# VectorE makes the low parts of all v tiles in the second expert product; GpSimd there only sends the gathers

## The edit

GpSimd's `v_lo_part` goes away, and VectorE's `low_v` now takes every tile, with one signal in place of two. Tile 1 gets a place of its own, after `low_w(0)`; later odd tiles come in the loop at `low_v(j + URING)`, where even ones were. GpSimd keeps its wait for the end of the first product and then only sends gathers.

```diff
-        v_lo_even = sig("v_lo_even", NK // 2)
-        v_lo_odd = sig("v_lo_odd", NK // 2)
+        v_lo_ready = sig("v_lo_ready", NK)
...
-            pr.need(v_lo_odd if j % 2 else v_lo_even, j // 2 + 1)
+            pr.need(v_lo_ready, j + 1)
...
-                def v_lo_part(j):
-
-                    if j % 2:
-                        pool.wait_ge(v_hi_ready.sem, layer * v_hi_ready.per_layer + j + 1)
-                        pr.mark(nc.gpsimd.tensor_tensor(v_lo[:, j % VRING], v_tile(j), v_hi[:, j % VRING].bitcast(F32),
-                                                        ALU.subtract), v_lo_odd)
-
-                v_lo_part(1)
                 gather_u(SLOTS - 1)
-                v_lo_part(3)
                 pool.wait_ge(a_full.sem, layer * a_full.per_layer + NK)
                 sent = 0
                 for j in range(1, NK):
-                    if j + URING < NK:
-                        v_lo_part(j + URING)
...
                 def low_v(j):
 
-                    if j % 2 == 0:
-                        dve.wait_ge(v_hi_ready.sem, layer * v_hi_ready.per_layer + j + 1)
-                        pr.mark(nc.vector.tensor_tensor(v_lo[:, j % VRING], v_tile(j), v_hi[:, j % VRING].bitcast(F32),
-                                                        ALU.subtract), v_lo_even)
+                    dve.wait_ge(v_hi_ready.sem, layer * v_hi_ready.per_layer + j + 1)
+                    pr.mark(nc.vector.tensor_tensor(v_lo[:, j % VRING], v_tile(j), v_hi[:, j % VRING].bitcast(F32),
+                                                    ALU.subtract), v_lo_ready)
...
                 low_w(0)
+                low_v(1)
                 weights_first(2)
```

More of the change, by code:

```diff
@@ L520, in _ @@
                 if layer > 0:
-                    sp.wait_ge(v_lo_even.sem, layer * v_lo_even.per_layer)
-                    sp.wait_ge(v_lo_odd.sem, layer * v_lo_odd.per_layer)
+                    sp.wait_ge(v_lo_ready.sem, layer * v_lo_ready.per_layer)
                 load_panel(0)
```

## The computation

```python
act = jax.nn.gelu(jnp.einsum('thkd,td->thk', u[idx], xb).astype(jnp.float32), approximate=False)
return jnp.einsum('thk,thkd->td', (gate * act).astype(xb.dtype), v[idx])
```

## The kernel as it stood

| | before |
|---|---|
| median of three runs | 3295.42 us (3294.73 to 3295.57) |
| span of the profiled execution | 3293.9 us |
| TensorE (PE) busy over the span | 3230.2 us, 98% |
| VectorE (DVE) busy | 2485.1 us, 75% |
| GpSimd (POOL) busy | 1946.2 us, 59% |
| PE busy in 1200 to 1600 us (second product, first layer) | 100.0 us of each 100 us, granted clock 1.00 |
| DVE busy in the four 100 us stretches of it | 88.4 to 89.5 us |
| PE's waits for `w_lo` (line 1961), both layers | 2.9 us, 2 times |

### One profiled run, no edit

The page is one execution under the profiler, slowest core; times in us unless marked ns, Lnnn a source line. Parts: engine busy times, 40 slices in busy tenths (PEclk is TensorE's granted clock), DMA queues, the critical chain, the costliest instruction groups (busy, mean ns, idle before and its releaser), DMA issues. The chain is left out here.

```text
span 3293.9 us, 47713 instructions
## 1 busy us (share of the span) xinstructions
PE 3230.2 (98%) x17562; PEld 2880.6 (87%) x17562; DVE 2485.1 (75%) x4630; ACT 1479.1 (45%) x2868; POOL 1946.2 (59%) x1276
## 2 busy tenths in 40 slices
PE   8999999999999999999999999999999999999998
PEld 6887789999999988888878878899999999888886
DVE  7665469876976589888865744798769656888888
ACT  4544113566666433333344531245666664333332
POOL 4503776666677655555455047766666776555553
PEclk9999999999999999999999999999999999999999
DMA  4211325688899999999722013257888999999995
GB/s 151 90 46 39 103 77 199 232 302 298 298 338 349 354 389 374 365 369 360 266 84 96 34 52 102 90 198 264 296 297 300 351 352 354 388 371 364 370 366 195
DMA packets 312920, 817.13 MB, mean 248 GB/s; under 512 B 22512, under 2 KB 119792, under 8 KB 309360
## 3 DMA queue, kind: packets, MB, share of 16 engines
q1 hardware_dynamic: 112496, 348.98, 30.6%
q0 software_dynamic: 73728, 268.47, 21.0%
q10 hardware_dynamic: 126464, 196.63, 17.1%
HBM read 712.79 MB, written 101.19 MB: 247 GB/s over the span
## 5 line engine op out<-in xcount | busy, mean ns | idle before, releaser
L1374 POOL TENSOR_TENSOR u_lo<-panel,u_hi 128x1024 fp32r<-128x1024 f32 x256 | 619.1, 2419 | 313.8 <-ACT u_hi L1168 310.2
L610 PE MATMUL ps<-hT_hi,u_lo 128*128 128x384 f32 x2048 | 700.3, 342 | 0.0
L610 PE MATMUL ps<-hT_lo,u_hi 128*128 128x384 f32 x2048 | 684.7, 334 | 0.0
L610 PE MATMUL ps<-hT_hi,u_hi 128*128 128x384 f32 x2048 | 684.6, 334 | 0.0
L610 PE MATMUL ps<-v_hi,w_lo 128*128 128x512 f32 x1536 | 597.9, 389 | 3.0 <-DVE w_lo L1961 2.9
L610 PE MATMUL ps<-v_hi,w_hi 128*128 128x512 f32 x1536 | 597.6, 389 | 0.0
L610 PE MATMUL ps<-v_lo,w_hi 128*128 128x512 f32 x1536 | 597.5, 389 | 0.0
L1230 ACT CAST v_hi<-panel 128x1024 fp32r<-128x1024 f32 x256 | 270.1, 1056 | 633.8 <-PE ps L610 626.8
L1391 POOL TENSOR_TENSOR v_lo<-panel,v_hi 128x1024 fp32r<-128x1024 f32 x128 | 313.9, 2452 | 370.8 <-ACT v_hi L1230 370.5
L1168 ACT CAST u_hi<-panel 128x1024 fp32r<-128x1024 f32 x256 | 268.5, 1049 | 441.9 <-PE ps L610 434.9
L1326 POOL TENSOR_TENSOR ring_lo<-panel,ring_hi 128x512 fp32r<-128x512 f32 x244 | 349.0, 1436 | 146.9 <-ACT ring_hi L985 136.6
(11 more groups left out here) (273 smaller groups left out, 5706.1 us busy)
## 6 DMA issues: line engine op xcount, KB each, us to landing
panel<-in_u SPq DMA_DIRECT2D x256, 512.0 KB
panel<-in_v SPq DMA_DIRECT2D x256, 512.0 KB
gate_scratch<-arena ACTq DMA_DIRECT2D x24, 2048.0 KB
act_scratch<-arena ACTq DMA_DIRECT2D x124, 384.0 KB
arena<-act_scratch ACTq DMA_DIRECT2D x62, 768.0 KB
arena<-gate_scratch ACTq DMA_DIRECT2D x62, 768.0 KB
panel<-in_w_in SPq DMA_DIRECT2D x28, 1024.0 KB, 5.2
panel<-in_wq SPq DMA_DIRECT2D x16, 1024.0 KB, 5.1
```

What stands on the lines that cost most here:

```text
L610: mm = nc.tensor.matmul(o, lhs[a], rhs[b_], start=(start and n == 0), stop=(stop and n == 2))
L1374: pr.mark(nc.gpsimd.tensor_tensor(u_lo[:, j % URING].rearrange("p c n -> p (c n)"), u_tile(j), u_hi[:, j % URING].rearrange("p c n -> p (c ...
```

## Forecast, written ahead of the run

The prediction took TensorE to bound the second product, which nearly all keeps its time; the only gain was 1.3 us at the ends of both layers, giving 3294.1 us, range 3290.5 to 3296.5.

## Timing with the edit

Run time stayed within half a per cent, up by 0.25%.

The changed kernel takes 3304.72 us (median of ten runs, 3302.71 to 3308.21) where the kernel before takes 3295.98 us (ten runs, 3294.73 to 3297.38). The ratio is 1.0025, with a 95% interval of 1.0016 to 1.0033: slower by 8 to 9 us, and outside the predicted range. The profiled execution has a span of 3304.0 us, 10.1 us more than before.

What follows compares the result with a forecast made beforehand.

Steps and rivals of the forecast that it cites:

- VectorE keeps up: Second product: without GpSimd's subtraction low parts of w take 0.56 us, so VectorE does 358 us of work in 400.
- The rival named in the prediction: Second product: low part of w stays at 1.33 us, some 85 us lost, near 3380 us; slower was given 0.07.
- The end of each layer: Chain through VectorE at layer's end: last low parts take 2.1 us instead of 2.76, winning 0.65 us per layer, 1.3 both.
- GpSimd's freed time lies off the path: Second product: the time GpSimd gains by no longer subtracting does not affect the critical path; no size given.

## Looking back

### Why the prediction was wrong

**VectorE keeps up: right.** Each operand of the product is split into a high part, which ScalarE casts, and a low part, which is what is left. The forecast was that VectorE's subtraction for a low part of w is slow only while GpSimd subtracts, falls to 0.56 us without it, and that VectorE then has 358 us of work in 400 us of the product. Measured were 556 ns in place of 1331 in the mean, and 354.7 us. The Trainium skill, page "SBUF — State Buffer", section "Who interferes with whom", says that a VectorE instruction with two SBUF inputs contends with a GpSimd instruction that reads SBUF, and that the port pair which the two engines share is an exclusive lock. The traces agree: before, a low part of w begun at 1382.42 us ended at 1383.99, 0.42 us after GpSimd's subtraction (1380.88 to 1383.57), and with no such subtraction left the longest of the second product's 256 low parts of w takes 559 ns, where one took 2855.

**The rival named in the prediction: did not happen.** It had the low part of w stay at 1.33 us for a reason other than GpSimd, and the kernel near 3380 us.

**The end of each layer: right in the trace, not settled in the time.** Some 0.65 us a layer were to be won from the last low parts, which hold up the layer norm behind the product, 1.3 us in both layers. In the last layer this piece of the chain went from 2.76 to 2.07 us. With the gathers spaced again, the median was 3294.76 us against 3296.09, 1.3 us less, but the interval of that ratio, 0.9988 to 1.0006, includes no gain at all.

**"GpSimd's freed time lies off the path": wrong, and this is the step that failed.** The forecast gave it no term, and left TensorE full from the start of the product. GpSimd's arithmetic did not hold up TensorE there, but its subtractions set when its next instructions came, and these are DMAs of 0.5 MB each, which gather rows of v. The subtractions followed ScalarE's casts, which TensorE paces, and so spread the first eight row gathers from 1135 to 1163 us. Freed, GpSimd sent them all by 1144 us, into DMA engines that were full already. The fetch of the gates for the third group of tiles, on ScalarE's DMA queue, was issued at the same time as before and landed 31.8 us later in place of at most 23.1; VectorE waited 7.25 us for it before it could make the weights, TensorE waited 4.72 us for the low part of a weight, and a lower clock behind that wait lost some 3 us more, by estimate. In the second layer TensorE's waits were 1.67 and 1.87 us; before the 1.87 VectorE had waited 4.36 us for a gate fetch that landed 29.9 us behind its issue.

This burst is the main cause, and the runs show it from both sides. With VectorE making all low parts of v as in the change, but the gathers held near their old times by a wait (the eighth at 1163.17 us, 1163.11 before), the kernel took 3294.76 us, as before. With GpSimd making the odd low parts as before, but its gathers sent in a burst, it took 3305.28 us, as the change does (3304.72). With the change and half the burst, four gathers, it took 3296.28 us. Not shown is how the loss grows with the burst between four gathers and eight.

The trace before held the warning: it shows the DMA engines full, at a busy share of 1.04 and 1.06 in the two stretches of 10 us from 1136 to 1156 us, and GpSimd's gathers in ones and twos between its subtractions. The prediction looked at GpSimd's time and not at what GpSimd does next.

### What to carry to other kernels

When work is taken off an engine that also issues DMAs, look at what that work was pacing: an instruction taken away ahead of a transfer can move the transfer earlier, and where the DMA engines are full, as here, earlier for one queue can be later for another. Ask which transfer has a consumer on the critical path (here the gates) and which has slack (here gathers eight rows ahead), and pace the second by a semaphore wait, not by the accident of an engine being busy. A ring of eight buffers is a permission to send eight transfers at once, and four gathers ahead served here without the loss.

### What the runs showed of the hardware

Full DMA engines did not share by bytes. From 1146 to 1156 us in the changed kernel, just after the burst, the queues of gathers and of fetches had 741 and 750 packets, nearly the same, but 2.66 and 0.38 MB (3.6 and 0.5 KB a packet), so the queue with large packets took seven times the bytes. In the last 4 us of this stretch the third queue, with the tiles of v, had nearly the same count too: 200 packets of gathers, 208 of fetches, 207 of tiles. The Trainium skill, page "DMA: Bandwidth & Descriptors", section "Queues, rings and completion order", says that a DMA engine goes round the queues that have work and takes a packet from each; the equal counts agree. So the gate fetch, in packets of 0.5 KB, got the small share beside gathers with packets of 3.6 KB.

In the changed kernel a wait of 4.72 us of TensorE, which ended at 1164.33 us, was followed by a mean granted clock of 0.78 from 1166 to 1176 us, so part of that stretch ran at 1.2 GHz. In the kernel before with the burst, the stretch of 20 us that holds a wait of 2.54 us (1156 to 1176 us) has 1.00, and the one with a wait of 3.34 us (2786 to 2806 us) 0.91. The same stretch of the changed kernel's second layer, with waits of 1.67 and 1.87 us, has 1.00.
